# Spreading both gate groups of a loop body ahead of its first block

### What is the reference?

```python
uc = u_emb[ic]
act = jax.nn.gelu(jnp.einsum('cd,ced->ce', xc, uc))
vc = v_emb[ic]
return jnp.einsum('ce,ced->cd', (gc * act).astype(vc.dtype), vc)
```

### What was edited?

On TensorE, a body of up stages 1 to 3 (from the second body on) spreads both groups first and then computes both blocks; before, each group was spread just ahead of its own block. The first body keeps the old order. On VectorE, tables and sums of the two groups follow tiles 0 and 1 instead of tiles 0 and 2, and the two unrelated `ada_product` steps follow tiles 2 and 3 instead of 1 and 3. The waits of every operation keep their meaning, and the same instructions are executed.

```diff
                 if quarter > 1:
                     pe.wait_ge(sem("peer_added"), 2 * quarter - 3)
 
-                def spread_body(j, added=0):
+                def up_block(j, b):
+                    pe.wait_ge(act_free, 2 * j + (ACT_BLOCKS[up] + b + 1))
+                    block_product(up, j, b, PS[:, b, 0:S])
+
+                def spread_body(j):
                     for b in range(2):
-                        if b and added:
-                            pe.wait_ge(sem("peer_added"), added)
                         spread_parts(2 * j + b, n_before, b, 2 + 2 * b)
-                        pe.wait_ge(act_free, 2 * j + (ACT_BLOCKS[up] + b + 1))
-                        block_product(up, j, b, PS[:, b, 0:S])
-
-                spread_body(0, 2 * quarter - 2)
+                    for b in range(2):
+                        up_block(j, b)
+
+                for b in range(2):
+                    if b and quarter > 1:
+                        pe.wait_ge(sem("peer_added"), 2 * quarter - 2)
+                    spread_parts(b, n_before, b, 2 + 2 * b)
+                    up_block(0, b)
                 if quarter > 1:
                     pe.wait_ge(sem("peer_added"), 2 * quarter - 2)
                     ada_sum(f"down{quarter - 2}", 3, acc_down)
@@ -2381,11 +2387,11 @@
                 def body(j):
                     for u in range(4):
                         low(j + (f + 1), u)
-                        if u % 2 == 0:
-                            key_rows(2 * j + (2 + u // 2), n_before, (quarter - 1) * EB, u // 2)
-                            apply_parts(2 * j + u // 2, n_before, quarter - 1, u // 2, 2 + u // 2 * 2)
+                        if u < 2:
+                            key_rows(2 * j + (2 + u), n_before, (quarter - 1) * EB, u)
+                            apply_parts(2 * j + u, n_before, quarter - 1, u, 2 + u * 2)
                         else:
-                            ada_product(f"up{quarter}", j, u // 2, ada, acc_up)
+                            ada_product(f"up{quarter}", j, u - 2, ada, acc_up)
 
                 with dve.Fori(0, 3) as j:
                     body(j)
```

### What did one profiled run look like?

One profiled execution on the slowest core, in us unless ns is written; L12 is line 12 of the kernel. 1 busy time (PEld: TensorE's weight loads), 2 busy tenths in 40 slices (PEclk: granted clock), 3 DMA queues, 4 the chain that ended last, 5 costly groups with the idle time before them and its releaser, 6 DMA issues.

```text
span 3227.3 us, 62331 instructions
## 1 busy us (share of the span) xinstructions
PE 3181.5 (99%) x20656; PEld 2853.2 (88%) x20656; DVE 2406.0 (75%) x3933; ACT 1592.6 (49%) x2283; POOL 642.2 (20%) x635
## 2 busy tenths in 40 slices
PE   8999999999999999999999999999999999999997
PEld 8898899999889998899978888888998888888996
DVE  6665568499778997799999776445899878655456
ACT  4755545433453344533444456655666444444443
POOL 1050048200111001100000114887221111100000
PEclk9999999999999999999999999999999999999999
DMA  6435555566786668866655884666776887765444
GB/s 213 144 111 164 181 167 182 190 213 214 246 265 222 211 219 257 265 211 211 203 176 177 261 265 158 188 193 199 242 239 203 296 273 237 255 196 189 146 136 157
DMA packets 185939, 667.85 MB, mean 207 GB/s; under 512 B 24192, under 2 KB 24416, under 8 KB 184528
## 3 DMA queue, kind: packets, MB, share of 16 engines
q1 hardware_dynamic: 149984, 545.91, 52.7%
q0 software_dynamic: 35824, 120.19, 12.1%
HBM read 663.82 MB, written 2.18 MB: 206 GB/s over the span
## 4 chain that ended last, share of the span: by engine, by line
PE 87%; DVE 5%; issue 3%; ACT 3%; POOL 1%; DMA 0%; DVEq 0%; POOLq 0%; ACTq 0%; SPq 0%
PE PS L573 11%; PE PS L575 11%; PE PS L574 11%; PE PS L587 7%; PE PS L992 7%; PE PS L996 7%; PE PS L994 7%; PE PS L588 4%; PE PS L715 2%; PE PS L717 2%; PE PS L716 2%; PE PS L1176 2%; PE PS L1180 2%; PE PS L1178 2%; POOL w_lo L484 1%
## 5 line engine op out<-in xcount | busy, mean ns | idle before, releaser
L1351 ACT ACTIVATE w_hi<-raw 128x1024 fp32r<-128x1024 f32 x1032 | 1091.3, 1059 | 1333.8 <-PE PS L575 614.3
L1937 DVE TENSOR_TENSOR w_lo<-raw,w_hi 128x1024 fp32r<-128x1024 f32 x872 | 1065.1, 1223 | 526.5 <-ACT w_hi L1351 520.4
L573 PE MATMUL PS<-xt,w_hi 128*128 128x256 f32 x2816 | 812.7, 289 | 2.4 <-DVEq L2070 2.1
L574 PE MATMUL PS<-xt,w_hi 128*128 128x256 f32 x2816 | 797.2, 283 | 0.0
L575 PE MATMUL PS<-xt,w_lo 128*128 128x256 f32 x2816 | 797.1, 283 | 0.0
L573 PEld LDWEIGHTS PS<-xt,w_hi 128*128 128x128 f32 x2816 | 540.2, 192 | 11.0 <-issue 10.3
L574 PEld LDWEIGHTS PS<-xt,w_hi 128*128 128x128 f32 x2816 | 540.6, 192 | 0.3
L575 PEld LDWEIGHTS PS<-xt,w_lo 128*128 128x128 f32 x2816 | 540.4, 192 | 0.0
L587 PE MATMUL PS<-xt,w_hi 128*128 128x512 f32 x1320 | 474.2, 401 | 5.9 <-DVE xt L1992 3.7
L484 POOL TENSOR_TENSOR w_lo<-raw,w_hi 128x1024 fp32r<-128x1024 f32 x160 | 385.4, 2427 | 352.3 <-ACT w_hi L1351 224.4
L992 PE MATMUL PS<-w_hi,st_hi 128*128 128x512 f32 x1024 | 401.9, 392 | 0.3
(11 more groups left out here) (435 smaller groups left out, 4600.3 us busy)
## 6 DMA issues: line engine op xcount, KB each, us to landing
raw<-in_u_emb SPq DMA_DIRECT2D x256, 512.0 KB, 3.6
raw<-in_v_emb SPq DMA_DIRECT2D x256, 512.0 KB, 4.4
ada<-in_ada_w POOLq DMA_DIRECT2D x240, 256.0 KB, 4.4
raw<-in_xbc SPq DMA_DIRECT2D x96, 512.0 KB, 3.6
raw<-in_z SPq DMA_DIRECT2D x80, 512.0 KB, 3.7
raw<-in_q SPq DMA_DIRECT2D x64, 512.0 KB, 3.5
raw<-in_a_out SPq DMA_DIRECT2D x64, 512.0 KB, 4.4
raw<-in_k SPq DMA_DIRECT2D x48, 512.0 KB, 4.8
```

Source lines behind the costliest of these rows:

```text
L573: pe.matmul(o, w_h, x_h, start=start, stop=False, skip_group_check=True)
L574: pe.matmul(o, w_h, x_l, start=False, stop=False, skip_group_check=True)
L1351: act.activation(w_hi[:, u, :], raw[:, u, :], ACT.Copy).then_inc(hi_done, 1)
L1937: dve.tensor_tensor(w_lo[:, u, :], raw[:, u, :], w_hi[:, u, :].bitcast(F32), ALU.subtract)\
```

### How fast was the old version?

| | |
|---|---|
| median of 3 runs | 3231.54 us (3227.74 to 3231.8) |
| profiled execution: its own time | 3228.94 us |
| profiled execution: span | 3227.3 us |
| TensorE (PE) busy | 3181.5 us, 99% |
| VectorE (DVE) busy | 2406.0 us, 75% |
| ScalarE (ACT) busy | 1592.6 us, 49% |
| stretch 1010 to 1200 us (in it the second of the three stages): DVE busy | 175.24 of 190 us |
| the same stretch: PE busy | 190.00 of 190 us |

### What was predicted before the run?

TensorE's matmuls set the up stages before; the change adds a loop of 12.65 us plus 0.1, about 12.75 per body, 0.41 more. Over 42 turns that is 17 us, giving 3248 us, range 3239 to 3258; slower 0.83.

### What happened to the run time?

The kernel needs nearly the same time, 0.48% more.

| | before | after |
|---|---|---|
| median | 3231.67 us (6 runs) | 3245.37 us (3244.65 to 3249.11, 6 runs) |
| ratio to before | | 1.0048, 95% interval 1.0038 to 1.0057 |
| profiled execution: own time, span | 3228.94, 3227.3 us | 3244.65, 3243.0 us |

The kernel became slower by 13.7 us from median to median, or 0.42%; the ratio of 1.0048 in the table is the estimate over the single runs, and its interval lies clear of 1. The instruction counts of all engines are those of before. From TensorE's first spread of gates to its last, 1137.4 us passed before (625.5 to 1762.9) and 1152.1 us after (623.9 to 1776.0), so this stretch, which holds the three stages, has 14.7 of the 15.7 us between the two spans.

What follows compares the result with a forecast made beforehand.

Steps and rivals of the forecast that it cites:

- the loop: Up stages, second spread to second spread through tile 0, ScalarE and two VectorE rounds: 12.65 us against 12.26, no slack.
- The slack that was there: Up stages before the change: group's sum done at 702.04, its banks wanted at 705.72, 3.7 us to spare.
- the handoff: Up-stage bodies: estimated 0.1 us, together with the weight load that no longer overlaps, making a body about 12.75 us.
- 14 turns: Each of three up stages: the first body keeps its order and does not stall, leaving 14 turns, 42 in all.
- the 17 of the forecast: Three up stages: 42 turns at 0.41 us more each, 17 us in all.
- The gain on the other side: Up stages: one return to fp32 saved per body, 0.08 us; if the loop closes in time, 3.4 us, for 3228.

### Why was the prediction right?

**The main cause.** With both groups spread ahead of the first block, the second group's PSUM banks are wanted again 12.3 us after they were filled, but VectorE empties them only 12.64 us after (12.68 in the second and third stages). In between lie tile 0's matmuls, ScalarE's split of that tile and two full VectorE rounds (low part, tables and sum of each group), and none can start before the one ahead of it. TensorE waited there in 44 of the 45 bodies with the new order, a body took 12.70 us in the first stage and 12.74 in the other two in place of 12.34, and the kernel went from 3231.67 to 3245.37 us. With the low part of tile 1, 1.14 us that lie in this loop without need, moved behind the second group's sum, the wait was gone and the kernel took 3226.29 us, beside 3230.19 for the kernel before. With 0.67 us of other VectorE work moved into the loop, a body took 0.67 us more and the kernel 3276.03 us.

**The slack that was there.** The prediction said that TensorE never waited and that 3.7 us were to spare before the change. With VectorE's new order alone there was 5.9 us of slack and no change in the time (ratio 0.9999). The slack was thrown away by spreading the second group one block earlier, and not by VectorE's order: with TensorE's new order alone the kernel took 3362.89 us.

**The size of a turn.** The prediction summed the loop to 12.65 us from rows of the kernel before and added 0.1 us for the handoff, an estimate that no row of before showed, 12.75 in all. The trace after has 3.50 + 1.09 + 3.99 + 4.06 = 12.64 in the first stage and 0.04 us more in the other two. The handoff was sized too large: 0.06 us there, 0.05 in the second stage. So a body cost 0.36 us more in the first stage and 0.39 in the others, beside 0.41 in the forecast.

**The number of turns.** The prediction said that the first body of each stage, which keeps the old order, leaves 14 turns that stall in each of three stages. The matmul rows show these 42, but the rows of the weight loads show 44: in the second and third stages the first turn was held as well, by some 0.26 us (0.95 us for the two spreads, where 0.69 passed in the first stage). So the margin that the old order of the first body gives was there in the first stage alone; this cost about half a microsecond. With 0.67 us more in the loop all 45 waited.

**The sum.** 14 bodies at 0.36 us, 28 at 0.39 and the three first turns (0.06 us won in one, 0.2 lost in each of the other two) make 16.2 us, beside the 17 of the forecast. From TensorE's first spread of gates to its last, the profiled executions differ by only 14.7 us, because that of the kernel before lost 1.5 us at half clock: from 1016 to 1018 us the granted clock was 0.50, and one step between spreads took 7.65 us in place of 6.17.

**The gain on the other side.** The first fp32 matmul behind a spread takes a longer step, and with both spreads side by side there is one such step less per body. The prediction took 0.08 us for it, and 3.4 us in all if the loop closed in time. With the low part moved behind the sum, and so without the wait, a body took 12.28 to 12.29 us, 0.06 less than before, which is about 3 us over 45 bodies; the kernel was 3.9 us faster (ratio 0.9988, 0.9979 to 0.9998). That mechanism is real and a little smaller than was named. The change as made hides it under 17.6 us of waiting.

**The final time.** 3248 us were forecast and 3245.37 measured, inside 3239 to 3258. About 1 us of the 2.6 between them is the sum, 16.2 and not 17. The rest is no more than single runs of one kernel differ by (3227.74 to 3231.96 before, 3244.65 to 3249.11 after).

**What was left open.** The banks could also be taken out of the loop by giving the second group a second pair of them, in turns. The Trainium skill, "Perfetto Trace Analysis", section "Matmuls", advises to rotate independent matmul groups through different PSUM banks, so that the emptying of one overlaps the next. This kernel does so over two groups; the trace agrees as far as it goes, since the wait appears where the time between two uses of the same pair falls short of the time to empty it. More pairs were not tried, and banks are scarce here: in the kernel's code these stages use two for the blocks, four for the spreads and one for other sums.

### What carries over to other kernels?

When a step is moved earlier, count the circle and not only the step: from the moment a buffer is filled, through everything that must happen before it is emptied, to the moment it is wanted again. If that circle is longer than the busy engine's own work per body, the difference is paid body after body (here in 44 of 45), even when the engine that empties the buffer still idles. Then look in the circle for work that need not be there: moving one operation of 1.14 us out of it turned 14 us lost into 3 to 4 gained.

### What did the runs show of the hardware that was not expected?

A recorded wait can be shorter than the stall. After the change the second spread has an idle of 0.24 us in front of it, and the 42 of them add to 11.1 us; but between the starts of the two spreads lie 0.76 us, where 8 spread matmuls step through in 0.35 when nothing waits (16 in 0.70 in the run without the wait). The stall was 0.41 us: the recorded ends of pipelined matmuls cover part of it. Steps from start to start gave the right size, and the weight loads nearly so (44 waits, 17.6 us, 0.4 each). In two places the matmul rows show no wait at all, where the two spreads took 0.26 us longer and the weight load ahead of the second has a wait of 0.24 us.

Waits of 2.05 us in every body went along with a slower clock. With TensorE's new order alone the granted clock was 0.50 from about 702.5 to 705.7 us, starting 1.3 us after the end of such a wait, and the matmuls stepped by 0.21 us where they step by 0.12. That is the lower of the clock's two levels, 1.2 in place of 2.4 GHz. It did not come in the body before, behind an equal wait, where the granted clock was 1.00 from 686.70 on; 21 of 42 bodies were longer by some 1.5 us. That the waits bring it is argued from this and not shown: the kernel before has one such stretch in these stages too (0.50 from 1016 to 1018 us), with no wait of that length ahead of it. The Trainium skill, "TensorE: Matmul & The Clock Gate", section "What's actually happening", says that the clock knows two levels and that TensorE's recent activity sets which one; on the levels this trace agrees, with 0.50 and 1.00, while no run here isolates what sets them. After the change as made, with its short waits, the granted clock was 1.00 in the body shown.
